# Expert tiles and gathered rows in one order through GpSimd's queue; one-hots without GpSimd

### What does this kernel compute?

```python
def peer(xn, w_q, sub_keys, u, v):
    ...
    top_s, top_i = lax.top_k(sc, PEER_TOPK)
    cand = top_s[:, :, 0, :, None] + top_s[:, :, 1, None, :]
    best_s, best_c = lax.top_k(cand.reshape(t, PEER_HEADS, PEER_TOPK * PEER_TOPK), PEER_TOPK)
    ...
    expert = i1 * N_KEYS + i2
    gate = jax.nn.softmax(best_s, axis=-1)
    def chunk_fn(args):
        xc, ec, gc = args
        act = jax.nn.gelu(jnp.einsum('cd,chkd->chk', xc, u[ec]))
        return jnp.einsum('chk,chkd->cd', (gc * act).astype(xc.dtype), v[ec])
```

### What was edited?

All 256 tiles of a layer are issued by GpSimd, in one fixed sequence with the gathered rows. During the spread of the gates GpSimd does no arithmetic: ScalarE makes the column one-hots of 26 batches (square, then relu), VectorE those of the other 16 by comparison. VectorE takes four instead of seven steps of the rows between the batches. SyncE loads the gate weights of the following step once tile 248 of 256 is used, before after tile 192 had been issued.

```diff
+COLUMNS_BY_ACT = [b for b in range(BATCHES) if b % 8 not in (1, 4, 6)]
...
 def sync_peer(k, l):
-    for i in range(2 * NKEYS):
-        if i < TILES:
-            sp.wait_ge(*S.block_done(l, B_PQ + (1 if i < 4 else 2)))
-        else:
-            sp.wait_ge(*S.tile_used(l, i - TILES))
-        src = ...
-        sp.dma_start(k.tile[i % TILES], src).then_inc(S.tile_loaded[i % TILES].sem, 16)
-        if i == NKEYS + 64:
-            for b in range(2):
-                sp.dma_start(k.w_ple[b], ...)
+    sp.wait_ge(*S.tile_used(l, 2 * NKEYS - 8))
+    for b in range(2):
+        sp.dma_start(k.w_ple[b], wg[l, :, :, b * BLK:(b + 1) * BLK]).then_inc(S.gate_weights_loaded.sem, 16)
...
 def scalar_columns(k, l):
-    for b in range(BATCHES):
+    for n, b in enumerate(COLUMNS_BY_ACT):
         hot = k.hot[b % 3][:, 0]
-        if b % 2 == 0:
-            act.wait_ge(*S.col_squared(l, b // 2))
-        else:
-            ...
+        if b >= 3:
+            act.wait_ge(*S.spread(l, b - 3))
+        for j in range(BATCH):
+            a_ = act.activation(hot[:, j, :], k.const["iota"], ACT.Square, bias=columns[:, BATCH * b + j:BATCH * b + j + 1])
+        a_.then_inc(S.col_squared.sem, 1)
+        act.wait_ge(*S.col_squared(l, n))
         act.activation(hot, hot, ACT.Relu, scale=-2.0, bias=1.0).then_inc(S.col_hot_ready.sem, 1)
...
 def vector_gating(k, l):
+            if b not in COLUMNS_BY_ACT:
+                for j in range(BATCH):
+                    n = BATCH * b + j
+                    a_ = v.tensor_scalar(k.hot[b % 3][:, 0, j, :], k.const["iota"], turned_[:, 1, n:n + 1], 0.0, ALU.add, ALU.is_equal)
             a_.then_inc(S.row_hot_ready.sem, 1)
...
 def vector_peer(k, l):
     for b, _ in enumerate(vector_gating(k, l)):
-        if b % 6 == 5:
+        if b % 10 == 9:
             next(rows)
...
 def pool_block_one(k, l):
-    rows = pool_rows(k, l, uf, vf)
-    for _ in range(16 + 3 * 32 + 6):
-        next(rows)
-    for b in range(0, BATCHES, 2):
-        ...
-        k.settle_g(pool.tensor_tensor(hot, k.const["iota"]..., columns..., ALU.add))
-        pool.tensor_tensor(hot, hot, hot, ALU.mult).then_inc(S.col_squared.sem, 1)
-        if b % 6 == 4:
-            next(rows)
-    pool.wait_ge(*S.spread(l, BATCHES - 1))
-    pool.memset(k.xT[:, :, 0:GATHERED], 0.0).then_inc(S.padded.sem, 1)
+    tiles, rows = pool_tiles(k, l), pool_rows(k, l, uf, vf)
+    fetched = 0
+    for i in range(2 * NKEYS):
+        if i < TILES:
+            ahead = 0
+        elif i < NKEYS:
+            ahead = 4 + (i - TILES) * 108 // (NKEYS - TILES)
+        elif i < NKEYS + TILES:
+            ahead = 116
+        else:
+            ahead = 122 + (i - NKEYS - TILES) * 134 // (NKEYS - TILES)
+        while fetched < ahead:
+            next(rows)
+            fetched += 1
+        next(tiles)
+        if i == NKEYS + TILES - 1:
+            pool.wait_ge(*S.spread(l, BATCHES - 1))
+            pool.memset(k.xT[:, :, 0:GATHERED], 0.0).then_inc(S.padded.sem, 1)
     for _ in rows:
         pass
+
+def pool_tiles(k, l):
+    for i in range(2 * NKEYS):
+        if i < TILES:
+            pool.wait_ge(*S.block_done(l, B_PQ + (1 if i < 4 else 2)))
+        else:
+            pool.wait_ge(*S.tile_used(l, i - TILES))
+        src = ...
+        pool.dma_start(k.tile[i % TILES], src).then_inc(S.tile_loaded[i % TILES].sem, 16)
+        yield
```

More of the change, by code:

```diff
@@ L191, in __init__ @@
         self.row_hot_ready = sig("gated_one_hot_of_row_ready", BATCHES)
-        self.col_hot_ready = sig("one_hot_of_column_ready", BATCHES)
-        self.col_squared = sig("column_distance_squared_by_pool", BATCHES // 2)
-        self.col_squared_act = sig("column_distance_squared_by_act", BATCHES // 2)
+        self.col_hot_ready = sig("one_hot_of_column_ready", len(COLUMNS_BY_ACT))
+        self.col_squared = sig("column_distance_squared", len(COLUMNS_BY_ACT))
         self.spread = sig("gates_spread", BATCHES)
@@ L649, in sync_peer @@
 def sync_peer(k, l):
-    S, sp, io = k.S, k.nc.sync, k.io
-    wg = io["w_ple_gate"].rearrange("l (k p) c -> l p k c", p=P)
-    for i in range(2 * NKEYS):
-        if i < TILES:
-            sp.wait_ge(*S.block_done(l, B_PQ + (1 if i < 4 else 2)))
-        else:
-            sp.wait_ge(*S.tile_used(l, i - TILES))
-        src = io["peer_u_tiles"][l, i] if i < NKEYS else io["peer_v"][l, (i - NKEYS) * NKEYS:(i - NKEYS + 1) * NKEYS, :]
-        sp.dma_start(k.tile[i % TILES], src).then_inc(S.tile_loaded[i % TILES].sem, 16)
-        if i == NKEYS + 64:
-            for b in range(2):
-                sp.dma_start(k.w_ple[b], wg[l, :, :, b * BLK:(b + 1) * BLK]).then_inc(S.gate_weights_loaded.sem, 16)
+    S, sp = k.S, k.nc.sync
+    wg = k.io["w_ple_gate"].rearrange("l (k p) c -> l p k c", p=P)
+    sp.wait_ge(*S.tile_used(l, 2 * NKEYS - 8))
+    for b in range(2):
+        sp.dma_start(k.w_ple[b], wg[l, :, :, b * BLK:(b + 1) * BLK]).then_inc(S.gate_weights_loaded.sem, 16)
 def tensor_weights(k, l, b):
@@ L917, in tensor_peer @@
             ten.wait_ge(*S.pair_gated(l, b - 4))
-        ten.wait_ge(*S.col_hot_ready(l, b))
+        if b in COLUMNS_BY_ACT:
+            ten.wait_ge(*S.col_hot_ready(l, COLUMNS_BY_ACT.index(b)))
         ten.wait_ge(*S.row_hot_ready(l, b))
@@ L1516, in pool_block_one @@
     pool.dma_start(k.gain_row, io["norm_ffn"][l:l + 1, :].to_broadcast([P, D])).then_inc(S.peer_loaded.sem, 16)
-    rows = pool_rows(k, l, uf, vf)
-    for _ in range(16 + 3 * 32 + 6):
-        next(rows)
-    columns = k.mem["pickT"][:, 1, :]
-    pool.wait_ge(*S.picks_copied(l, 1))
-    for b in range(0, BATCHES, 2):
[L1523 to L1529, removed]
-        pool.tensor_tensor(hot, hot, hot, ALU.mult).then_inc(S.col_squared.sem, 1)
-        if b % 6 == 4:
-            next(rows)
-    pool.wait_ge(*S.spread(l, BATCHES - 1))
-    pool.memset(k.xT[:, :, 0:GATHERED], 0.0).then_inc(S.padded.sem, 1)
+    tiles, rows = pool_tiles(k, l), pool_rows(k, l, uf, vf)
[10 more added lines that the diff above has]
+        while fetched < ahead:
+            next(rows)
+            fetched += 1
[3 more added lines that the diff above has]
+            pool.memset(k.xT[:, :, 0:GATHERED], 0.0).then_inc(S.padded.sem, 1)
     for _ in rows:
         pass
+def pool_tiles(k, l):
+    S, pool, io = k.S, k.nc.gpsimd, k.io
+    for i in range(2 * NKEYS):
[3 more added lines that the diff above has]
+            pool.wait_ge(*S.tile_used(l, i - TILES))
+        src = io["peer_u_tiles"][l, i] if i < NKEYS else io["peer_v"][l, (i - NKEYS) * NKEYS:(i - NKEYS + 1) * NKEYS, :]
+        pool.dma_start(k.tile[i % TILES], src).then_inc(S.tile_loaded[i % TILES].sem, 16)
+        yield
 def pool_rows(k, l, uf, vf):
```

### What does the profiler show before the change?

The page is one execution under the profiler, slowest core; times in us unless marked ns, Lnnn a source line. Parts: engine busy times, 40 slices in busy tenths (PEclk is TensorE's granted clock), DMA queues, the critical chain, the costliest instruction groups (busy, mean ns, idle before and its releaser), DMA issues. The chain is left out here.

```text
span 4626.0 us, 50566 instructions
## 1 busy us (share of the span) xinstructions
PE 3801.7 (82%) x21190; PEld 3368.1 (73%) x21190; DVE 1998.9 (43%) x3761; ACT 755.5 (16%) x1515; POOL 816.3 (18%) x764
## 2 busy tenths in 40 slices
PE   8999867867747899997777675678979889988888
PEld 7886857867646688866677675576868778877887
DVE  2221286685333223125766943334434351524342
ACT  1220111230000113001112300001223210123220
POOL 0000132344222000002223432210002130002130
PEclk9999999968989999999999598898989989999999
DMA  5334599947999433438999199992421103431102
GB/s 191 128 129 159 139 243 265 263 103 196 252 240 251 143 137 137 146 129 198 249 249 256 35 264 251 250 226 93 140 75 46 46 10 121 146 97 41 55 10 96
DMA packets 335457, 717.71 MB, mean 155 GB/s; under 512 B 43354, under 2 KB 155326, under 8 KB 335102
## 3 DMA queue, kind: packets, MB, share of 16 engines
q1 hardware_dynamic: 261118, 528.50, 39.8%
q0 software_dynamic: 74112, 185.98, 17.0%
HBM read 713.26 MB, written 1.05 MB: 154 GB/s over the span
## 5 line engine op out<-in xcount | busy, mean ns | idle before, releaser
L929 PE MATMUL bank<-l_of_block_or_outputs_of,weights 128*128 128x168 f32 x4096 | 652.2, 316 | 290.6 <-DMA weights<-peer_v 287.3
L929 PEld LDWEIGHTS bank<-l_of_block_or_outputs_of,weights 128*128 128x128 f32 x4096 | 600.9, 194 | 341.9 <-DMA weights<-peer_v 338.2
L908 PE MATMUL bank<-normed_T,weights 128*128 128x168 f32 x4096 | 641.3, 315 | 208.3 <-DMA weights<-peer_u_tiles 172.7
L908 PEld LDWEIGHTS bank<-normed_T,weights 128*128 128x128 f32 x4096 | 600.9, 194 | 248.5 <-DMA weights<-peer_u_tiles 103.2
L1661 PE MATMUL bank<-normed_T,weights 128*128 128x256 f32 x2304 | 523.6, 388 | 0.0
L682 PE MATMUL bank<-normed_T,weights 128*128 128x256 f32 x2304 | 509.4, 380 | 2.5 <-ACT l_of_block_or_outputs_of L1043 2.5
L1418 DVE SCALAR_TENSOR_TENSOR weights<-weights,normed 88x1024 f32<-88x1024 f32 x256 | 314.6, 1229 | 416.5 <-DMA weights<-peer_u,experts 414.2
L1661 PEld LDWEIGHTS bank<-normed_T,weights 128*128 128x128 f32 x2304 | 446.8, 196 | 63.7 <-issue 2.0
L682 PEld LDWEIGHTS bank<-normed_T,weights 128*128 128x128 f32 x2304 | 433.5, 190 | 62.9 <-ACT l_of_block_or_outputs_of L1043 3.3
L1554 POOL DMA_INDIRECT weights<-peer_u,experts x256 | 261.6, 1022 | 743.2 <-DVE weights L1418 553.9
L1554 POOL DMA_INDIRECT scratch<-peer_v,experts x128 | 133.8, 1045 | 327.4 <-DVE normed L1430 164.1
(11 more groups left out here) (369 smaller groups left out, 5102.6 us busy)
## 6 DMA issues: line engine op xcount, KB each, us to landing
weights<-peer_u_tiles SPq DMA_DIRECT2D x256, 512.0 KB, 17.2
weights<-peer_v SPq DMA_DIRECT2D x256, 512.0 KB, 18.3
weights<-w_in SPq DMA_DIRECT2D x80, 1024.0 KB, 5.3
weights<-w_in SPq DMA_DIRECT2D x38, 2048.0 KB, 7.7
weights<-w_branch SPq DMA_DIRECT2D x12, 2048.0 KB, 7.7
weights<-w_peer_q SPq DMA_DIRECT2D x8, 2048.0 KB, 8.6
weights<-w_out SPq DMA_DIRECT2D x4, 2048.0 KB, 7.7
l_of_block_or_outputs_of<-w_ple_gate SPq DMA_DIRECT2D x4, 2048.0 KB, 48.9
```

The lines of the kernel that those rows point to most:

```text
L908: m = ten.matmul(bank[:, u * DENSE:(u + 1) * DENSE], lhsT=k.tile[i % TILES][:, j * P:(j + 1) * P], rhs=k.xT[:, j, GATHERED:], start=j == 0 ...
L929: m = ten.matmul(ps[j // 2][:, (j % 2) * DENSE:(j % 2 + 1) * DENSE], lhsT=k.tile[n % TILES][:, j * P:(j + 1) * P], rhs=k.act[:, i, :], sta ...
```

### How fast was the old version?

| | |
|---|---|
| time, median of 2 (lowest to highest) | 4624.43 us (4620.46 to 4628.41) |
| profiled execution, its time and its span | 4627.53 us, 4626.0 us |
| busy PE / DVE / ACT / POOL | 3801.7 / 1998.9 / 755.5 / 816.3 us |
| hardware queue q1 / software queue q0 | 528.50 MB / 185.98 MB |
| peer_u tiles (256 in two layers) | 512 KB each, median 17.2 us from issue to landing |
| peer_v tiles (256) | 512 KB each, 18.3 us |
| gathered rows (512 transfers) | 22.5 to 23.3 us |
| one weighted row on VectorE, dot product / sum | 1.23 / 1.29 us |
| w_ple_gate (4 in two layers) | 2048 KB each, 48.9 us |

### What was expected?

The prediction took transfers to bound both tile stages and VectorE the spread of the gates. Only the later gate weights counted: 4624 - 17 gives about 4605 us, range 4500 to 4740.

### Did it help?

The edit cost 4.7% of the run time.

The changed kernel takes 4841.75 us (4838.2 to 4845.3) against 4624.43 us: 1.047 times as long, with a 95% interval of 1.042 to 1.052. The profiled execution took 4838.2 us, its span is 4836.9 us.

The account below looks back on a forecast made before the run.

Parts of the forecast that it names:

- The transfers set the pace of both tile stages: peer_u and peer_v tile stages: DMA share 1.03 and 1.04, while TensorE works 79 and 42 of 100 us.
- a new order of the same bytes is worth little: Tile stages: the change keeps every byte, so at 250 to 266 GB/s reordering gains little.
- The spread stays as it is, 117 us: Spread of the gates, between the tile stages: VectorE-bound, 113.7 of 118 us busy; new one-hot split makes 117 us.
- Half of the gate weights' 17 us a layer slides behind the last tile: End of peer_v tiles: the 4.2 MB load takes 17 us a layer, half hidden; 17 us gained in two layers.
- Holding back tiles for a row's buffer costs nothing: GpSimd's issue sequence: row-buffer waits also delay tiles, put at nothing, VectorE being busy at most 76 of 100 us there.
- GpSimd can keep up: Tile issue: GpSimd issues 512 transfers a layer at about 1 us each, within 890 us.
- the software queue itself is dearer: Rival, 268 MB of tiles: software queue's own price adds about 195 us, about 4,820 us; slower by over 2% got 0.25.
- one ordered queue ends contention: Rival, transfers: one ordered queue replacing two gains some per cent, down to about 4,510 us; faster by over 2% got 0.25.

### Why was the prediction wrong?

The main cause of the measured 217 us: in the changed kernel the tiles stand in one queue behind gathers of 88 rows, and each packet of 4 KB (one row of a tile or of a gather) takes 286 to 288 ns instead of 258 to 266, while the DMA engines are full in both kernels. With the gathers widened to 96 rows, which leaves out 40 empty four-byte packets a gather, the changed kernel took 4677.5 us with 9% more bytes in the rows; with the tiles alone given back to the other queue, in the same written order, it took 4678.3 us. Both are 1.008 to 1.009 of before, where the change was 1.047. The 40 us or so that remain go with the written order: with the tiles in the other queue and free of that order the kernel took 4639.7 us, the time of before.

- *The transfers set the pace of both tile stages.* Right, and more so than said: the tile stages grew by 222 us at a DMA share of 1.00 to 1.03.
- *At 250 to 266 GB/s a new order of the same bytes is worth little.* This is the step that failed. It took the rate for a property of the chip or of the bytes. It was neither: in the changed kernel the same bytes moved at 221 to 230 GB/s, and with gathers of 128 rows, more bytes, at up to 409. A share of 1.03 says that all engines have a packet under way, not that a packet takes its shortest time. With no rows beside them the tiles of the kernel before took 164 ns a packet and moved 400 GB/s (391 packets between 497 and 501 us, the first tiles of a layer); next to gathers a packet took 260 ns. That was there to be seen in the trace of before, in its transfers from 492 to 504 us, each figure a fortieth of the stretch (busy tenths, then GB/s):

```profile
DMA  0000000000005879799999999999999400000000
GB/s 0 0 0 0 0 0 0 0 0 0 0 0 68 232 246 369 273 341 410 410 423 410 396 369 396 423 410 382 410 437 410 164 14 0 0 0 0 0 0 0
```

- *The spread stays as it is, 117 us.* Mis-sized: it fell from 118 and 120 us to 108 in each layer. The sum took 1.14 + 1.10 us for each of 42 batches and 1.10 for each of the 16 column steps. In the trace the first pair comes every 2.08 us, as each instruction starts before the last one ends, and the column step adds 0.78 us. It bought nothing on the whole: with the tiles given back to SyncE and the rest of the change kept the kernel took 1.0004 (0.998 to 1.003) of before. In that kernel the first spread moved 17 GB/s for 108 us, in the kernel before 49 GB/s for 118 us: 3.9 MB that must now move in the tile stages, 16 us at 250 GB/s, more than the 10 us that the spread is shorter.
- *Half of the gate weights' 17 us a layer slides behind the last tile, 17 us in all.* No run shows a gain of that size: the kernel with the tiles given back to SyncE loads the gate weights late too, and its interval allows a gain of at most 9 us for spreads and weights together. The two weren't taken apart.
- *Holding back tiles for a row's buffer costs nothing.* Wrong, but small: with the written order kept and the tiles in the hardware queue the kernel took 1.0086 (1.0058 to 1.0115) of before, about 40 us. With gathers of 128 rows in one queue no such cost shows (4194.5 us, one run, against 4191.4 for the kernel before with such gathers). That GpSimd can keep up was right: it was busy 226 of 518 us.
- *The other side: the software queue itself is dearer, 14.8 against 17.9 GB/s an engine, giving 4,820 us.* The time was close, the reason was not, and the 4,820 lay outside the prediction's own range, which ended at 4740. With plain transfers of 96 rows in place of the gathers the software queue alone took 4646.9 us and the hardware queue alone 4682.3. The two ratios compared different stretches: q1, the hardware queue, also held 260 MB of weights that travelled without rows beside them (in the page after, 260.03 MB at 16.2% of 16 x 4836.9 us is 20.7 GB/s an engine). Where both queues ran together in the kernel before, a 4 KB packet took 269 ns from the software queue q0 and 265 from q1 in the peer_v tiles (1140 to 1300 us), and 269 against 251 in the peer_u tiles (600 to 850 us), not the 21% of the ratios.
- *Or one ordered queue ends contention, down to 4,510 us.* Nothing of the kind shows: with plain rows of 96 or 88 one queue took 4646.9, 4682.3 and 4649.9 us, none under the kernel before.

What is shown and what is argued: that the gather of 88 rows, in one queue with the tiles, is what costs the time, is shown by changing its rows alone (96: 4677.5 us; 128: 4194.5 us) and the tiles' queue alone (4678.3 us). That 11 engines get eight rows and 5 get only empty packets is read from lone gathers, as the records don't name the engine: with 88 rows a median of 11 packets are under way at once and with 128 rows 15 or 16, and 88 rows take as long as 128 (2.31 to 2.56 us against 2.34 to 3.06). It agrees with a rule of the Trainium skill, "DMA: Bandwidth & Descriptors", section "Why a DMA increments its semaphore by 16 and not by 1": a transfer uses the largest number of engines, at most 16, that divides its partitions, which is 11 for 88 and 16 for 96 and 128. That section of the Trainium skill excepts some plain transfers issued by GpSimd, and plain transfers of 88 rows did differ here: they left 8 empty packets and not 40, and the kernel took 4649.9 us. Why a gather on 11 engines lengthens the packets behind it stays open; no run here looks inside a packet.

### What carries over to other kernels?

A full DMA share is not the top rate: look at how long one packet takes, and compare it with the same packet in a stretch where its kind of transfer runs alone. Here, 260 ns against 164 ns was worth more than any order of the issues: gathers of 128 rows instead of 88 brought the kernel before from 4627.0 to 4191.4 us, though 40 of the rows are fetched for nothing. Before plain transfers and gathers are put into one queue, make each of them cover all 128 partitions, or at least a number of rows that brings no empty packets (96 here, which lost 0.8% where 88 lost 4.7%).

### What did the runs show of the hardware that was not expected?

- More bytes, less time: the software queue q0 of the kernel before carries 185.98 MB, with gathers of 128 rows 269.78 MB, and the kernel is 9.4% faster (packets, MB, share of 16 engines' span):

```profile
q1 hardware_dynamic: 261118, 528.50, 34.8%
q0 software_dynamic: 74112, 269.78, 16.5%
```

- Rows of 88 or 96 beside tiles of 128 rows, plain or gathered, from either queue: 252 to 271 ns a packet of 4 KB and 238 to 266 GB/s between 1140 and 1300 us; only gathers of 88 in the tiles' own queue are worse. Rows of 128: 163 and 164 ns, 407 and 408 GB/s. The lines of that stretch, of the change with gathers of 96 and then of 128 (length, busy PE, PEld, DVE, ACT, POOL, then PEclk, DMA share, GB/s):

```profile
1140.00:1300.00 160.00, 116.81 (x711) 105.53 (x710) 61.31 (x75) 0.43 (x2) 75.01 (x95) 0.97 1.03 266
```

```profile
1140.00:1300.00 160.00, 150.25 (x947) 135.31 (x946) 81.97 (x96) 0.43 (x2) 110.21 (x120) 1.00 1.03 407
```

  96 rows are even over the engines (no empty packets) and still slow, so evenness is not all. Nor does it need tiles beside it: in lone gathers the 4 KB packets that started later than 1.2 us took 197 to 248 ns on average with 88 rows and 159 to 165 with 128. The Trainium skill, "DMA: Bandwidth & Descriptors", section "The descriptor swizzle", says that in a transfer to 128 partitions each engine writes its own port of the on-chip memory. If transfers of 88 or 96 rows deal the partitions otherwise, engines would meet at ports; the traces agree in that only transfers of 128 rows are fast side by side, and no run here shows the ports themselves. Nor does any run separate this from a plainer rival, that 88 or 96 rows fill only the first partitions of the memory and so load it unevenly.
- The Trainium skill, "DMA: Bandwidth & Descriptors", section "Rules for kernel authors", says that spreading transfers over issuing engines brings no bandwidth. With gathers of 128 rows that holds (4191.4 us with two queues, 4194.5 with one). With gathers of 88 rows it doesn't: 4678.3 us with the tiles in the other queue and the order kept, 4841.75 in one.
- The software queue isn't slower than the hardware queue in any pair measured here: 4646.9 against 4682.3 us with plain rows of 96 (one run each), and up to 409 GB/s with tiles and even gathers.
